# First row panel multiplied between the transposes of x, with other orders of the first roundings

### Which function is being tuned?

```python
def rms_norm(x, g):
    x32 = x.astype(jnp.float32)
    y = x32 * lax.rsqrt(jnp.mean(x32 * x32, axis=-1, keepdims=True) + EPS)
    return (y * g.astype(jnp.float32)).astype(x.dtype)

def project_inputs(xn, pos, w_in, q_g, k_g, kidx_g, gla_wa2, gla_ba):
    B, T, _ = xn.shape
    h = xn @ w_in        # (tokens x 1024) @ (1024 x N_IN), q is the first 512 columns
...
```

### What was edited?

Parts 0, 1, 2, 4, 5 and 6 of panel 0 are multiplied between the transposes: one behind token tile 1, two behind tile 2, two behind tile 3, one behind tile 4. For this the first two k tiles of `in` are split by prompt token tile as each tile arrives, panel 0 is loaded behind the first tile of x in place of the second, and it is rounded and lowered in two halves, behind the first tile's copy. The later splits of these two k tiles cover the sample tokens only. ScalarE rounds panel 1 behind the second split in place of the eighth, the squares of x come one panel later, and so does `rstd`. `row_part` itself is moved out of `body`; all it gains is the waits for the early halves.

```diff
--- before.py
+++ after.py
@@ -80,6 +80,7 @@
 QZ_AT = 3
 TOPK_EACH = 2
 TOPK_AT = ((1, 1, 1, 2), (1, 1, 1, 2), (1, 1, 1, 2), (1, 1, 1, 2))
+EARLY_PARTS = {1: (0,), 2: (1, 4), 3: (2, 5), 4: (6,)}
 Y_STORES = {3: 0, 6: 4, 7: 7}
 
 FILL = {"intra": 2.0, "intra_out": 1.5, "kv": 1.0, "sround": 2.0, "attn": 1.0, "attn_pv": 0.4, "attn_t": 0.2, "heads": 2.5,
@@ -481,6 +482,8 @@
             self.add("gains")
             self.weights(0)
             for kt in range(KD):
+                if kt == 2:
+                    self.weights(1)
                 self.split_in(1, kt)
         first = {}
         for p, (kind, _, _) in enumerate(LAYER_PANELS):
@@ -490,17 +493,18 @@
         self.norm_order = [step[0][1:] for step in normed]
         for p in range(base, first["gq"]):
             self.start(p)
-            if p == 0:
+            if p == 1:
                 self.add("xstat")
             for i in range(KD):
-                self.add("part", p, i)
+                if p or not any(i in parts for parts in EARLY_PARTS.values()):
+                    self.add("part", p, i)
                 if p < first["rqi"]:
                     due = 2 * NTILE
                 else:
                     due = NTILE
                 if p >= first["rkv"] and i in (0, 4) and len(normed) > due:
                     self.extra_step(normed.pop(0)[0])
-            if p == base + 1:
+            if p == base + (1 if self.layer else 2):
                 self.rstd(1)
             self.finish(p)
         assert len(normed) == NTILE
@@ -885,6 +889,10 @@
         once = semaphore("once")
         y_stored = semaphore("y_stored")
         x_filled = semaphore("x_filled")
+        early_hi = semaphore("early_hi")
+        early_lo = semaphore("early_lo")
+        first_hi = semaphore("first_hi")
+        first_lo = semaphore("first_lo")
         x_filled_too = semaphore("x_filled_too")
         in_read = semaphore("in_read")
         ga_cleared = semaphore("ga_cleared")
@@ -1247,7 +1255,7 @@
             for t in range(NTILE):
                 src = A["x_prompt"][0, t * P:(t + 1) * P, :] if t < 4 else A["x_sample"].rearrange("b s d -> (b s) d")
                 e.dma_start(x_rows[0:tile_rows(t), t, :], src).then_inc(x_loaded[t], 16)
-                if t == 1:
+                if t == 0:
                     load_panel(0)
             e.wait_ge(x_loaded[2], 16)
             load_panel(1)
@@ -1384,6 +1392,51 @@
                                   ident[0:2 * KD + 1, 0:2 * KD + 1])
                 ins.then_inc(ready(("gains",)), 1)
 
+            def row_part(p, i):
+
+                kind, idx, _ = PANELS[p]
+                t, kt, width = i % 4, 2 * idx + i // 4, ROW_W[kind]
+                g, bank_t = plan.groups[p][t // 2], row_bank(p, t)
+                cols = slice(i // 4 * width, (i // 4 + 1) * width)
+                hi_w, lo_w = w_hi[:, p % 2, cols], w_lo[:, p % 2, cols]
+                first, last = kt == 0, kt == KD - 1
+                if first and g >= 2:
+                    if PANELS[p - 1][0] in ROWS:
+                        e.wait_ge(rows_out[t], row_no(kind) - 1)
+                    elif t % 2 == 0:
+                        e.wait_ge(free(("g", g - 2)), emptied(("g", g - 2)))
+                if p == 0:
+                    if i == 0:
+                        e.wait_ge(first_lo, 1)
+                    elif i >= 4:
+                        e.wait_ge(w_lo_done, 1)
+                    e.wait_ge(early_lo, 2 * t + kt + 1)
+                elif kind == "rq" and t == 0:
+                    e.wait_ge(split_lo, split_no(("norm", 1, kt)) + 1)
+                tok = token_slice(t)
+                out = bank_t[:, 0:width]
+                e.matmul(out, in_hi[:, kt, tok], hi_w, start=first, stop=False)
+                e.matmul(out, in_hi[:, kt, tok], lo_w, start=False, stop=False)
+                ins = e.matmul(out, in_lo[:, kt, tok], hi_w, start=False, stop=last)
+                if last:
+                    ins.then_inc(row_ready[t], 1)
+                if t < 3:
+                    return
+                key = ("rs", kind)
+                if first:
+                    e.wait_ge(free(key), opened(key))
+                if kind == "rq":
+                    e.wait_ge(sample_lo, nth(kt + 1, KD))
+
+                e.matmul(aux[:, bank(key), 0:width], s_both[:, kt, :], hi_w, start=first, stop=False,
+                         skip_group_check=True)
+                ins = e.matmul(aux[0:NS, bank(key), 0:width], s_both[:, kt, 0:NS], lo_w, start=False,
+                               stop=last, skip_group_check=True)
+                if last:
+                    ins.then_inc(ready(key), 1)
+                elif i == KD - 1:
+                    ins.then_inc(row_part_done, 1)
+
             e.wait_ge(ident_loaded, 16)
             turn_gains(0)
             for t in range(NTILE):
@@ -1400,54 +1453,17 @@
                         ins = e.transpose(aux[:, 2 * (t % 2) + half, k * P:k * P + n],
                                           x_rows[0:n, t, kt * P:(kt + 1) * P], ident[0:n, 0:n])
                     ins.then_inc(x_turned, 1)
+                for i in EARLY_PARTS.get(t, ()):
+                    row_part(0, i)
             e.wait_ge(x_filled, NTILE)
             e.wait_ge(x_filled_too, NTILE)
 
             def body():
-                def row_part(p, i):
...
                 def part(p, i):
 
                     kind, idx, parts = PANELS[p]
                     slot_w = p % 2
-                    if i == 0:
+                    if i == 0 and p:
                         e.wait_ge(w_lo_done, p + 1)
                     if kind in ROWS:
                         return row_part(p, i)
@@ -1911,6 +1927,13 @@
                     lowered[0] = p + 1
 
                     n = panel_cols(p)
+                    if p == 0:
+                        for half, up, down in ((0, (first_hi, 1), first_lo), (1, (w_hi_done, 1), w_lo_done)):
+                            cols = slice(half * ROW_W["rq"], (half + 1) * ROW_W["rq"])
+                            e.wait_ge(*up)
+                            e.tensor_tensor(w_lo[:, 0, cols], w_raw[:, 0, cols], w_hi[:, 0, cols].bitcast(F32),
+                                            ALU.subtract).then_inc(down, 1)
+                        return
                     e.wait_ge(w_hi_done, p + 1)
                     if p >= 2:
                         e.wait_ge(*panel_done(p - 2))
@@ -1999,10 +2022,18 @@
                 e.activation(x_t[:, 4:8, token_slice(t)],
                              aux[:, 2 * (t % 2) + 1, :].rearrange("p (k n) -> p k n", k=4)[:, :, 0:tile_rows(t)],
                              ACT.Copy).then_inc(x_filled_too, 1)
-                if t == 1:
-                    n = panel_cols(0)
+                if t == 0:
+                    e.wait_ge(free(("gains",)), emptied(("gains",)))
+                if t < 4:
+                    e.wait_ge(x_filled, t + 1)
+                    for kt in range(2):
+                        e.activation(in_hi[:, kt, token_slice(t)], x_t[:, kt, token_slice(t)], ACT.Copy,
+                                     scale=gains[:, 0, kt:kt + 1]).then_inc(early_hi, 1)
+                if t == 0:
                     e.wait_ge(raw_ready[0], 16 * RAW_READY[0])
-                    e.activation(w_hi[:, 0, 0:n], w_raw[:, 0, 0:n], ACT.Copy).then_inc(w_hi_done, 1)
+                    for half, done in ((0, first_hi), (1, w_hi_done)):
+                        cols = slice(half * ROW_W["rq"], (half + 1) * ROW_W["rq"])
+                        e.activation(w_hi[:, 0, cols], w_raw[:, 0, cols], ACT.Copy).then_inc(done, 1)
 
             def x_stats():
 
@@ -2154,7 +2185,8 @@
                             e.activation(in_hi[:, kt, 0:HALF], x_t[:, kt, 0:HALF], ACT.Copy,
                                          scale=gains[:, layer, gain:gain + 1]).then_inc(split_hi, 1)
                             continue
-                        e.activation(in_hi[:, kt, :], x_t[:, kt, :], ACT.Copy,
+                        cols = slice(SEQ, NT) if layer == 0 and norm == 1 and kt < 2 else slice(0, NT)
+                        e.activation(in_hi[:, kt, cols], x_t[:, kt, cols], ACT.Copy,
                                      scale=gains[:, layer, gain:gain + 1]).then_inc(split_hi, 1)
                         if norm == 1:
                             e.activation(s_both[:, kt, 0:NS], x_t[:, kt, SEQ:NT], ACT.Copy,
@@ -2401,6 +2433,12 @@
                 e.tensor_copy(x_t[:, 0:4, token_slice(t)],
                               aux[:, 2 * (t % 2), :].rearrange("p (k n) -> p k n", k=4)[:, :, 0:tile_rows(t)]).then_inc(
                                   x_filled, 1)
+                for kt in range(2 if t < 4 else 0):
+                    tok = token_slice(t)
+                    e.wait_ge(early_hi, 2 * t + kt + 1)
+                    e.scalar_tensor_tensor(out=in_lo[:, kt, tok], in0=x_t[:, kt, tok], scalar=gains[:, 0, kt:kt + 1],
```

(7 more changed lines are left out.)

### What does the profiler show before the change?

How to read it: one execution, slowest core, us unless ns; L and a number is a source line. 1 busy time by engine, 2 the same in 40 slices (tenths; PEclk the granted TensorE clock), 3 DMA queues, 4 the chain that set the end, 5 groups by cost and what they waited for, 6 DMA issues and landing times.

```text
span 1788.1 us, 33212 instructions
## 1 busy us (share of the span) xinstructions
PE 1730.0 (97%) x12738; PEld 1623.3 (91%) x12738; DVE 1088.5 (61%) x2089; ACT 798.6 (45%) x1544; POOL 782.0 (44%) x510
## 2 busy tenths in 40 slices
PE   7998999999999999999999999999999999999998
PEld 6885997889999999999988779978899999999998
DVE  2858785464688438528537677835647873583472
ACT  5443214564466336426444332336645652463352
POOL 2323451523446446446333334425234563563452
PEclk9999999999999999999999999999999999999999
DMA  4222234214323423413122222441323233233122
GB/s 160 76 80 70 71 85 121 71 37 131 95 65 94 114 60 95 121 40 89 55 81 77 66 72 78 106 117 48 95 84 95 72 95 106 60 95 115 52 56 80
DMA packets 263302, 151.05 MB, mean 84 GB/s; under 512 B 15910, under 2 KB 255594, under 8 KB 263146
## 3 DMA queue, kind: packets, MB, share of 16 engines
q1 hardware_dynamic: 262968, 148.86, 29.6%
q10 hardware_dynamic: 178, 0.07, 0.0%
HBM read 141.53 MB, written 7.37 MB: 83 GB/s over the span
## 4 chain that ended last, share of the span: by engine, by line
PE 81%; DVE 11%; ACT 4%; issue 3%; SPq 1%; DMA 0%; POOL 0%; ACTq 0%; DVEq 0%
PE prod L1480 38%; PE prod L1536 8%; PE prod L1537 8%; PE prod L1538 8%; PE prod L1424 2%; PE prod L1425 2%; PE prod L1426 2%; PE aux L1893 1%; PE aux L1881 1%; PE aux L1856 1%; ACT w_hi L2032 1%; DVE aux L2652 1%; PE aux L1654 1%; PE aux L1811 1%; PE aux L1829 1%
## 5 line engine op out<-in xcount | busy, mean ns | idle before, releaser
L1917 POOL TENSOR_TENSOR w_lo<-w_raw,w_hi 128x1024 fp32r<-128x1024 f32 (+2 forms) x160 | 368.8, 2305 | 714.3 <-ACT w_hi L2032 702.0
L2032 ACT ACTIVATE w_hi<-w_raw 128x1024 fp32r<-128x1024 f32 (+2 forms) x159 | 162.1, 1019 | 275.4 <-PE prod L1480 248.6
L1480 PE MATMUL prod<-in_hi,w_hi 128*128 128x288 f32 x1024 | 232.6, 308 | 6.9 <-DVE in_lo L2411 3.1
L1480 PE MATMUL prod<-in_hi,w_lo 128*128 128x288 f32 x1024 | 219.0, 295 | 0.0
L1480 PE MATMUL prod<-in_lo,w_hi 128*128 128x288 f32 x1024 | 218.6, 295 | 0.0
L1536 PE MATMUL prod<-t_hi,ff_hi 128*128 128x288 f32 x704 | 208.6, 296 | 1.1 <-ACT in_sum L2086 0.6
L1480 PE MATMUL prod<-mid_hi,w_hi 128*128 128x288 f32 x960 | 207.7, 298 | 2.0 <-DVE mid_lo L2411 2.0
L1537 PE MATMUL prod<-t_lo,ff_hi 128*128 128x288 f32 x704 | 207.9, 295 | 0.0
L1538 PE MATMUL prod<-t_hi,ff_lo 128*128 128x288 f32 x704 | 207.1, 294 | 0.0
L1480 PE MATMUL prod<-mid_lo,w_hi 128*128 128x288 f32 x960 | 206.3, 296 | 0.0
L1480 PE MATMUL prod<-mid_hi,w_lo 128*128 128x288 f32 x960 | 206.3, 296 | 0.0
(11 more groups left out here) (333 smaller groups left out, 3769.8 us busy)
## 6 DMA issues: line engine op xcount, KB each, us to landing
w_raw<-in_w_in SPq DMA_DIRECT2D x72, 512.0 KB, 3.8
ff_gate<-in_w_ffn_gu SPq DMA_DIRECT2D x44, 512.0 KB, 5.1
ff_up<-in_w_ffn_gu SPq DMA_DIRECT2D x44, 512.0 KB, 3.9
w_raw<-in_w_ffn_down SPq DMA_DIRECT2D x32, 512.0 KB, 3.8
w_raw<-in_w_o SPq DMA_DIRECT2D x16, 512.0 KB, 3.8
w_raw<-in_w_ffn_down SPq DMA_DIRECT2D x16, 384.0 KB, 3.3
k_pages<-in_cache_k SPq DMA_DIRECT2D x32, 128.0 KB, 2.0
v_pages<-in_cache_v SPq DMA_DIRECT2D x32, 128.0 KB, 2.0
```

Source lines behind the costliest of these rows:

```text
L1480: ins = e.matmul(slot(g)[:, h, :], w[:, slot_w, i * P:(i + 1) * P], a[:, i, h * HALF:(h + 1) * HALF], start=first, stop=last)
L1917: e.tensor_tensor(w_lo[:, p % 2, 0:n], w_raw[:, p % RAW_RING, 0:n], w_hi[:, p % 2, 0:n].bitcast(F32), ALU.subtract).then_inc(w_lo_done, 1)
L2032: e.activation(w_hi[:, p % 2, 0:n], w_raw[:, p % RAW_RING, 0:n], ACT.Copy).then_inc(w_hi_done, 1)
```

### How fast was the old version?

| What | us |
|---|---|
| median of 3 runs | 1791.74 |
| lowest, highest | 1791.66, 1791.77 |
| the profiled execution's own time | 1790.04 |
| span in the profile | 1788.1 |
| PE busy (97% of the span) | 1730.0 |
| VectorE busy (61%) | 1088.5 |
| ScalarE busy (45%) | 798.6 |
| GpSimd busy (44%) | 782.0 |

### Did it help?

The kernel needs nearly the same time, 0.14% more.

| | changed, us | before, us | ratio, 95% interval |
|---|---|---|---|
| first comparison, 22 runs each | 1795.28 (1791.46 to 1797.00) | 1791.76 (1790.33 to 1796.31) | 1.0014 (1.0008 to 1.0019) |
| second comparison, 11 and 21 runs | 1793.59 (1791.08 to 1797.82) | 1790.92 (1788.01 to 1796.48) | 1.0016 (1.0007 to 1.0025) |

Single executions of one kernel lie up to 8.5 us apart, so medians are compared, and a single trace is read for what happened in it, not for the size of the effect. The 22 executions of the changed kernel in the first comparison lie in two groups, ten at 1791.46 to 1793.95 us and twelve at 1795.21 to 1797.00, so its median stands in the upper group; by the means (1794.48 and 1792.18) the difference is 2.30 us, by the medians 3.52. The profiled execution of the changed kernel took 1795.54 us.

What follows compares the result with a forecast made beforehand. The prediction took TensorE as bound in the first 25 us by what reaches it. Panel 1 at 24.0 in place of 24.81 and perhaps 0.3 us later gave about 1 us off 1791.74: 1790.8 us, between 1788.8 and 1792.7.

Steps and rivals of the forecast that it cites:

- A new wait of TensorE ahead of part 0: Start, panel 0: part 0 needs half the lowered weights at about 11.5 us, two tiles transposed by about 9.7; wait 1.8 us.
- The last transposes: Start: standing behind the new wait and six parts, they end near 18.5 to 18.9 us in place of 13.4.
- Panel 1 at 24.0 in place of 24.81 us: Start of panel 1: rounded by 21.4 us, lowered by 24.0, so it starts at 24.0 in place of 24.81.
- The later kernel keeps the gain: Behind the start: 97% TensorE, keeps the gain; later squares and rstd give perhaps 0.3 us; sum about 1 us off 1791.74.
- the one way to slower: Transposes and early parts: the new 1.8 us wait lowers the clock to 0.50 for some 3 us; 1.5 us more, 1792.4.

### Why was the prediction wrong?

The change made the kernel slower, 1795.28 against 1791.76 us and 1793.59 against 1790.92 in a second comparison, because it puts two new idle stretches of TensorE on the path, 1.42 and 2.32 us long, and the work behind them runs at TensorE's lower clock level of 1.2 GHz. TensorE begins at that level in every trace, and with the first idle stretch it mostly stays there longer; behind the second the clock falls to it again. With both stretches filled by unused work the kernel took 1790.07 us, 3.52 us less than the change as it is in the same comparison.

Point by point:

- **A new wait of TensorE ahead of part 0**, for GpSimd's low half of panel 0, expected at 1.8 us: it came, at 1.42 us. The two tiles of transposes ahead of it ended at 10.3 and not at 9.7 us, as all sixteen ran at half clock. The last transposes were expected to end at 18.5 to 18.9 us; they ended at 17.9 in the trace in which the clock had risen by the end of the wait, and at 19.5 in the other trace of the changed kernel.
- **Panel 1 at 24.0 in place of 24.81 us**: near in size, 23.59 us where the early transposes behind the wait ran at full clock, and 25.18 where they ran at half. But the step that set it was another. The sum had GpSimd's low part of panel 1 come last, at 24.0; it was ready at 22.82, and TensorE waited for a VectorE split that ended at 23.44, as it took 2.36 us beside GpSimd in place of 0.81. That the two misses nearly cancel is luck.
- **The later kernel keeps the gain, a sum 1 us below before**: with both waits filled the first product of the gate's 17 rows, far behind the start, is 1.32 us ahead of before, so the gain lasts at least that far. The time, 1790.07 against 1790.92 us (0.9994, 0.9985 to 1.0003), is not clear of noise.
- **The step that failed**: the sum ran the new start at full clock behind the first wait and had no term for half clock. It left that to the one way to slower, worth 1.5 us: that the new wait ahead of part 0 lowers the clock. Half clock stood behind this wait in three of the four traces in which it was open, and cost 1.6 us at panel 1 (25.18 against 23.59), near that price; but the clock had not been lowered, it had not yet risen. For the second wait, ahead of panel 1, the prediction had nothing, though its own times left TensorE idle between the end of panel 0 and a panel 1 at 24.0. Behind this wait the clock fell in all three traces in which it was open, for 3.41 us each time, which costs 1.7 us of work. The gate product stood at 96.92 us in the trace with half clock behind the second wait alone, at 97.17 with it behind the first alone, at 98.50 and 98.54 with it behind both, at 95.32 with both waits filled, and at 96.64 before.
- **Why the half clock of before cost little**: behind its 2.28 us wait for the first split the clock fell in panel 0, which ended and then waited 1.06 us for GpSimd's low part of panel 1; that part comes off ScalarE's queue, and TensorE's speed has no say in it. A faster panel 0 would have waited longer. That is read from the releaser in the trace; no trace shows the kernel before with a full clock there. The change moved the half clock to where TensorE itself is waited for: the early transposes, on which every later split hangs, and panel 1, behind which no wait takes it up.

The same wait had different ends in one kernel: in two traces of the changed kernel, with the same 1.42 us wait, the clock rose before part 0 in one and at about 15.1 us in the other. The Trainium skill, "TensorE: Matmul & The Clock Gate", section "What's actually happening", says that the window of the monitor behind the clock is free-running and does not start anew with the kernel; these two traces agree with it, and do not prove it.

What stays open is the part behind the start. Of the 5.7 us between the first trace of the change and that of before, only 0.28 stood at the gate product; the second trace was 1.86 us behind there and 2.1 at its end. The first had three stretches of half clock behind 99 us that the trace of before lacks, the second had none of the three, and a kernel with only the order changed had one of them: they come and go. It is likely that the twelve executions of the change at 1795.21 us and above hold such stretches (their mean granted clock is 0.992 to 0.994, that of the other ten 0.995 or 0.996), but the trace of only one of them is kept. So how much of the 3.52 us that filling gave back is made in the start itself, and how much by later stretches that come with it, is not shown. Padding the 17 rows of the gate product to 128, tried against two of them, gave 1793.07 us, 1.0006 (0.9997 to 1.0014) of before, too near to the change's 1.0016 (1.0007 to 1.0025) to tell. Of the two waits only the second was also filled alone: 1792.35 us, 1.0006 (0.9998 to 1.0015) of before, against 0.9994 with both filled.

The half of the change that is only order (panel 1 rounded behind the second split, the squares and rstd one panel later) took 1790.62 us against 1791.96 (0.9992, 0.9984 to 1.0001): it leaves no wait ahead of panel 1, and so nothing there for the clock to fall in. In its trace panel 1 started at 22.07 us and the gate product at 93.69, 1.5 and 1.6 us ahead of the whole change with both waits filled. So no run shows that multiplying panel 0 between the transposes gains anything over this order alone.

### What carries over to other kernels?

Price a new wait of TensorE at its length and, as a second term with a chance of its own, at the stretch of half clock behind it, and ask of each such stretch whether another engine's chain hides it. At the start of a kernel, check by the durations of one shape whether the clock has risen at all. Where work is moved forward, look at the hole that it leaves in its old place. A wait of 1 to 2.5 us that can't be removed may be filled with unused matmuls: here filling two was worth 3.5 us and delayed nothing.

### What did the hardware show that was not expected?

- TensorE ran at half clock from its first transpose in all eight traces. In the four traces without a wait behind the sixteenth transpose the clock rose 3.5 to 5.8 us behind the first; with a wait of 1.42 us there it rose 8.3 to 8.9 us behind the first in three of four traces, and 4.3 us behind it in the fourth.
- A wait of 2.3 us, once the clock had risen, was followed by half clock in five of six traces.
- TensorE busy without a gap can also fall to half clock: behind the ten 17-row gate products at 96.92 us the clock stood at 0.50, with TensorE 100% busy on both sides. In the changed kernel, by stretch:

```profile
98.00:100.00 2.00, 2.00 (x10) 0.93 0.44 170
100.00:102.00 2.00, 2.00 (x11) 0.50 0.00 0
```

- Two VectorE operations with two inputs in SBUF, issued while GpSimd lowered a panel, ended only behind GpSimd: the split of 576 tokens that began at 21.08 took 2.36 us beside GpSimd's 20.45 to 22.82, and 0.81 us a little later without it; a split of 64 tokens at 27.07 took 2.50 us beside GpSimd's 26.83 to 29.47, in place of 0.27. So panel 1 was released, by VectorE, 0.6 us behind the end of its own weights.
